# Finishing the adaLN modulation kind by kind, and moving two thirds of layer 0's modulation jobs into the main loop

## The chip, the cores and the metric

The kernel runs on the 8 cores of one Trainium2 chip. Each core handles two of the 16 prompt streams and one of the 8 sample streams, with its own copy of the program and no traffic to the other cores. The metric is device time in microseconds (us) of the slowest core. The core's engines are TensorE (PE in the profile; its weight loads are PEld), VectorE (DVE), ScalarE (ACT), GpSimd (POOL, which here, four tiny constants aside, only issues transfers) and SyncE (SP, which loads and stores the activations).

## The reference

Two layers, each with separate weights, are applied to prompt streams (16 x 4096 x 1024) and to short sample streams (8 x 64 x 1024), in float32. Every layer begins with the modulation, which depends on the stream's conditioning vector `c` alone:

```python
mod = jax.nn.silu(c) @ w_ada + b_ada            # w_ada: 1024 x 6144 for each layer
sh1, sc1, g1, sh2, sc2, g2 = jnp.split(mod, N_MOD, axis=-1)
h = rms_norm(x, norm_mix_g) * (1.0 + sc1[:, None]) + sh1[:, None]
z = h @ w_in                                    # 1024 -> 1536: pool channels a, gates u, values v
...                                             # ya: pooled a through w_pool; yb: u * (W_spatial v + b)
x = x + g1[:, None] * (jnp.concatenate([ya, yb], axis=-1) @ w_out)
h2 = rms_norm(x, norm_ffn_g) * (1.0 + sc2[:, None]) + sh2[:, None]
f = jnp.square(jax.nn.relu(h2 @ w_ff1)) @ w_ff2 # 1024 -> 4096 -> 1024
x = x + g2[:, None] * f
```

A final RMSNorm follows the second layer. The kernel also returns some pooling rows and normalised `v` rows, which play no part here. The six pieces of `mod` are numbered as kinds 0 to 5 below: sh1, sc1, g1, sh2, sc2, g2.

## The kernel before

**Tiling.** A core's tokens are cut into 8 tiles of 1024 positions, each of two sub-tiles of 512, called sA and sB; the last tile carries 64 sample positions as a third, sC. The loop over `TL` runs tile after tile, and for each tile layer 0 and then layer 1. Activations lie feature-major, so that a matmul takes a 128 x 128 block of weights as the stationary operand and 512 positions as the moving one.

**Weights.** No weight matrix stays in SBUF, apart from small ones. Weights come in blocks of 1024 x 512 (or 2048 x 256) numbers, read as float32 and cast to bf16 by the transfer, into a ring of `RING = 5` slots. `acquire` hands out the next block in program order. `release` records the load of the block five places further on into the slot that comes free; POOL issues these loads in that order, and each waits for the last matmul that read its slot. So the load of block number n can't start before block n - 5 is used up, and the order in which the program asks for blocks is the order in which they are loaded.

**Start.** POOL issues five block loads and then three small loads (`WTraw`, `wpool`, `maskb`). `WT` is made from `WTraw` and `maskb`; TensorE's first work, eight small matmuls for the table `Bt`, waits for it, and everything else of TensorE stands behind that in its queue.

**Modulation.** `mod_job(l, j, hb)` takes half a kind: one block of `w_ada` and 32 matmuls of three columns, all of them into the PSUM bank `ps[7]` (`MB`), which nothing else uses. `mod_finish(l)` adds the bias for all six kinds in one VectorE instruction and makes the two scale tables `gm1` and `gm2` in four more. All twelve jobs of layer 0 and their finish stand ahead of the first normalisation. The twelve of layer 1 are spread by `mod_step` over the feed-forward part of tile 0, layer 0: eight in its first half, four in its second.

**Order around the change, in tile 0 and layer 0.** The mixing part takes three blocks (`bA`, `bU`, `bV` of `w_in`) and runs, on TensorE: statistics of sA, `a_groups` sA, statistics of sB, `u_groups` sA, `v_chunks` sA, `a_groups` sB, `spatial` sA, `u_groups` sB, `ya_groups` sA, `v_chunks` sB. Then come two blocks of `w_out` (`bO`) with `o_group` for sA (m = 0 to 3, `spatial` sB, m = 4 to 7, `ya_groups` sB among them) and for sB. Then the feed-forward part, in two halves, with four blocks of `w_ff1` and four of `w_ff2` each. In the second half the last three blocks of `w_ff2` are held together, and both sub-tiles go through them.

**Waits.** The class `Sched` records each operation with the names of what it reads and writes and turns these into semaphore waits. Two consequences matter. A `mod_job` writes the name `("ps", 7)`, so it waits for the VectorE instruction that last read it, a finish. And VectorE works strictly in the recorded order: a finish waits for all that is recorded ahead of it.

The helper lines that the profile names: L251 activations, L255 tensor-tensor, L259 and L260 tensor-scalar, L263 scalar-tensor-tensor, L273 all matmuls, L286 block loads.

Of the kernel before, what the change touches and what calls it, by code (L numbers as in the profile page):

```python
# [16 lines left out]
DEPTH = 2  # L17
# [146 lines left out]
def build_nc():  # L164
# [20 lines left out]
    with ExitStack() as es:  # L185
# [40 lines left out]
        def record(S, plan):  # L226
# [90 lines left out]
            def blk_out(l, i):  # L317
                return acquire(w_out[l, :, i * 512:(i + 1) * 512].rearrange("(k p) n -> p k n", p=128), 8)
# [35 lines left out]
            def mod_job(l, j, hb):  # L354
                c0 = j * 1024 + hb * 512
                slot, blk = acquire(w_ada[l, :, c0:c0 + 512].rearrange("(k p) n -> p k n", p=128), 8)
                mms = []
                for m in range(4):
                    cc = (j * 8 + hb * 4 + m) * 3
                    for k in range(KD):  # L360
                        mms.append((ps[MB][:, cc:cc + 3], blk[:, k, m * 128:(m + 1) * 128], scb[:, k, :],
                                    k == 0, k == KD - 1))
                mm(mms, [("ring", slot), "scb"], [("ps", MB)])
                release((slot, blk))

            def mod_finish(l):
                tt(mod[:, l, :, :], ps[MB][:, 0:144].rearrange("p (j b) -> p j b", b=3),
                   smallp[:, C_BADA + l * 48:C_BADA + (l + 1) * 48].unsqueeze(2).to_broadcast([128, 48, 3]), ALU.add,
                   [("ps", MB), "smallp"], [("mod", l)])
                for (gm, j0, cg) in ((gm1, 8, C_GMIX), (gm2, 32, C_GFFN)):  # L370
                    ts(gm[:, l, :, :], mod[:, l, j0:j0 + 8, :], 1.0, None, ALU.add, None, [("mod", l)], [("gm", l, j0)])
                    tt(gm[:, l, :, :], gm[:, l, :, :],
                       smallp[:, cg + l * 8:cg + (l + 1) * 8].unsqueeze(2).to_broadcast([128, 8, 3]), ALU.mult,
                       [("gm", l, j0), "smallp"], [("gm", l, j0)])

            for j in range(6):
                for hb in range(2):
                    mod_job(0, j, hb)
            mod_finish(0)
            mod_jobs = [(1, j, hb) for j in range(6) for hb in range(2)]  # L380

            def mod_step():
                if mod_jobs:
                    mod_job(*mod_jobs.pop(0))
                    if not mod_jobs:
                        mod_finish(1)

            tiles = []
            for b in range(2):
# [70 lines left out]
            def n_chain(sub, jr, l, which, b):  # L460
                si, s0, sn, xj, q = sub[:5]
                b = sub[5]
                x = xs[xj]
                for k in range(KD):
                    if which == 0:
                        stt(x[:, k, :sn], x[:, k, :sn], col(C_GFIN + k), rs[jr][:, :sn], ALU.mult, ALU.mult,
                            [("x", xj, k), ("rs", jr), "smallp"], [("x", xj, k)])
                    else:
                        gm = gm1 if which == 1 else gm2
                        j0 = 8 if which == 1 else 32  # L470
                        shj = 0 if which == 1 else 24
                        jt = rot("tf", NTF)
                        tt(tf[jt][:, :sn], x[:, k, :sn], rs[jr][:, :sn], ALU.mult, [("x", xj, k), ("rs", jr)], [("tf", jt)],
                           eng="dve")
                        act(h[:, k, s0:s0 + sn], tf[jt][:, :sn], AF.Identity, [("tf", jt), ("gm", l, j0), ("mod", l)],
                            [("h", k, si)], bias=mod[:, l, shj + k, b:b + 1], scale=gm[:, l, k, b:b + 1])

            def n_rest(sub, l, which, b):
# [124 lines left out]
            def spatial(l, sub):  # L603
                si, s0, sn, xj, q = sub[:5]
                cn = min(128, sn)
                nch = sn // cn
                for hh in range(4):
                    bk = rot("bank", NBANK)
                    mm([(ps[bk][:, c * cn:(c + 1) * cn], n_t[0:cn, c, hh * 128:(hh + 1) * 128], WT[0:cn, l * 4 + hh, 0:cn], True, True)
                        for c in range(nch)], [("n", c) for c in range(nch)] + ["WT"], [("ps", bk)], z=True)  # L610
                    jt = rot("tf", NTF)
                    stt(tf[jt][:, :sn].rearrange("p (c t) -> p c t", c=nch),
                        ps[bk][:, :sn].rearrange("p (c t) -> p c t", c=nch), col(C_GV + l * 4 + hh),
                        Bt[:, l * 4 + hh, 0:cn].unsqueeze(1).to_broadcast([128, nch, cn]), ALU.mult, ALU.add,
                        [("ps", bk), "smallp", ("Bt", l)], [("tf", jt)])
                    tt(yab[:, 4 + hh, s0:s0 + sn], tf[jt][:, :sn], u_t[:, hh, s0:s0 + sn], ALU.mult,
                       [("tf", jt), ("u", hh, si)], [("yab", 4 + hh, si)], z=True)

            def o_group(l, b, sub, m, slot, blk):
                si, s0, sn, xj, q = sub[:5]  # L620
                b = sub[5]
                mq = m % 4
                bk = rot("bank", NBANK)
                mm([(ps[bk][:, :sn], blk[:, k, mq * 128:(mq + 1) * 128], yab[:, k, s0:s0 + sn], k == 0, k == KD - 1)
                    for k in range(KD)], [("ring", slot)] + [("yab", k, si) for k in range(KD)], [("ps", bk)], z=True)
                stt(xs[xj][:, m, :sn], ps[bk][:, :sn], mod[:, l, 16 + m, b:b + 1], xs[xj][:, m, :sn],
                    ALU.mult, ALU.add, [("ps", bk), ("mod", l), ("x", xj, m)], [("x", xj, m)])

            def ff1_group(sub, fc, mq, slot, blk):
                si, s0, sn, xj, q = sub[:5]  # L630
# [7 lines left out]
            def ff2_group(l, b, sub, m, mq, slot, blk):  # L638
                si, s0, sn, xj, q = sub[:5]
                b = sub[5]  # L640
                bk = rot("bank", NBANK)
                mm([(ps[bk][:, :sn], blk[:, fc, mq * 128:(mq + 1) * 128], hid[:, fc, s0:s0 + sn], fc == 0, fc == 15)
                    for fc in range(16)], [("ring", slot)] + [("hid", fc, si) for fc in range(16)], [("ps", bk)], z=True)
                stt(xs[xj][:, m, :sn], ps[bk][:, :sn], mod[:, l, 40 + m, b:b + 1], xs[xj][:, m, :sn],
                    ALU.mult, ALU.add, [("ps", bk), ("mod", l), ("x", xj, m)], [("x", xj, m)])

            TL = [(ti, l) for ti in range(len(tiles)) for l in range(DEPTH)]
            first = tile_subs[0][0]
# [3 lines left out]
            for i, (ti, l) in enumerate(TL):  # L652
# [41 lines left out]
                if sB is not None:  # L694
                    a_groups(l, b, t0, is_sample, nsub, sB, *bA)
                    if sC is None:
                        release(bA)
                    spatial(l, sA)
                    if fin_late is not None:
                        fin_chain_def(fin_late)  # L700
                    pooling(l, t0, is_sample, sB)
                    u_groups(sB, *bU)
                    ya_groups(l, sA)
                    vgB = v_chunks(sB, *bV)
                    ln(l, is_sample, sB, vgB)
                    if sC is not None:
                        a_groups(l, b, t0, is_sample, nsub, sC, *bA)
                        release(bA)
                        u_groups(sC, *bU)
                        vgC = v_chunks(sC, *bV)  # L710
                    release(bU)
                    release(bV)
                else:
                    release(bA)
                    release(bU)
                    release(bV)
                    ya_groups(l, sA)
                    spatial(l, sA)
                bO = [blk_out(l, 0), blk_out(l, 1)]
                for m in range(4):  # L720
                    o_group(l, b, sA, m, *bO[0])
# [202 lines left out]
```

How the kernel before makes its waits and increments, by code:

```python
                def body(h):  # L137
                    waited = {}
                    for o in per_eng[eng_name]:
                        for d in o.deps:
                            if (not d.is_dma) and d.eng == "pe" and eng_name == "pe":
                                continue
                            sk, val = d.token
                            if waited.get(sk, 0) >= val:
                                continue
                            waited[sk] = val
                            h.wait_ge(sems[sk], val)
                        ins = o.fn(h) if o.fn is not None else None
                        if _KDEBUG and ins is not None:
                            _KTAGS[str(ins.ins.name)] = o.tag
                        if o.is_dma:
                            ins.then_inc(sems[o.sem], 16)
                        elif o.signal:
                            ins.then_inc(sems[o.eng], 1)
```

## Time and profile before

| | us |
|---|---|
| median of the two timed runs (5666.17 and 6341.59) | 6003.88 |
| the profiled execution, its own time | 5544.68 |
| its span (core 4, the slowest) | 5542.7 |
| spans of all 8 cores | 5510.8 to 5542.7 |
| TensorE matmul busy in that span | 4997.0 (90%) |
| VectorE, ScalarE busy | 2638.5 (48%), 1791.0 (32%) |
| mean granted TensorE clock, core 4 | 0.967 |

Times are counted from the start of the span. A group of matmuls that is merged into one row has its start, its length and the count of its instructions; in square brackets stands the idle time of the engine ahead of it and what ended that. The granted clock is given as a share of 2.4 GHz, so 0.50 is 1.2 GHz. "GB/s" is what the core's transfers wrote: a block counts 1 MB there, and twice that where it is read.

### The profile page before, as it was taken

Reading aid. Unit: us, or ns where it says so; the run is one execution under the profiler, and the core shown is the slowest. Engines: PE = TensorE matmul, PEld = TensorE weight load, DVE = VectorE, ACT = ScalarE, POOL = GpSimd, SP = SyncE. Lnnn points to the kernel's source line nnn. Section 1 sums busy time; section 2 is a strip of 40 time slices with the busy share of each in tenths; the row PEclk is TensorE's granted clock in tenths of the full one; section 3 lists DMA queues with packets and bytes.
Section 4 is the critical chain, followed back from the end, with each engine's and each line's share of the span. In section 5 each row is a group of like instructions: output and inputs, shape, how many; then the busy total and the mean of one; then the engine's idle time right before and its main releaser. Section 6 shows DMA issues by size and latency. Waiting matters only on the chain.

```text
span 5542.7 us, 71923 instructions; the slowest of 8 cores (5510.8 to 5542.7 us)
## 1 busy us (share of the span) xinstructions
PE 4997.0 (90%) x24442; PEld 2293.6 (41%) x24912; DVE 2638.5 (48%) x3967; ACT 1791.0 (32%) x3054; POOL 351.1 (6%) x367
## 2 busy tenths in 40 slices
PE   1899998999889997999979999899988999789798
PEld 0344443444344443444434444344434444344344
DVE  0635446263453636445373544636346363553644
ACT  0513234142432413333242333414233151431422
POOL 1010000000000000000000000000000000000000
PEclk9999999999999998999999999999999999899899
DMA  9596655545455455545455445454546445444343
GB/s 162 75 144 80 76 92 92 77 61 76 84 99 74 64 78 113 72 66 77 69 114 77 68 70 98 85 77 65 74 85 104 70 70 77 84 65 69 50 69 63
DMA packets 543535, 452.02 MB, mean 82 GB/s; under 512 B 9552, under 2 KB 509520, under 8 KB 543184
## 3 DMA queue, kind: packets, MB, share of 16 engines
q0 software_dynamic: 505904, 378.07, 49.4%
q1 hardware_dynamic: 37280, 69.34, 4.2%
q8 instruction: 213, 3.49, 0.3%
q14 instruction: 138, 1.13, 0.1%
HBM read 791.15 MB, written 34.28 MB: 149 GB/s over the span
## 4 chain that ended last, share of the span: by engine, by line
PE 67%; DVE 17%; issue 6%; DMA 5%; ACT 4%; another core or an unknown queue 1%; DVEq 0%; ACTq 0%; POOL 0%; SPq 0%; POOLq 0%
PE ps L273 67%; DVE rs L457 4%; DVE tf L255 3%; DMA xs<-x_fm 3%; DVE xs L263 2%; DVE pa L255 2%; DVE st L572 1%; DVE tf L263 1%; DMA y_fm<-xs 1%; DVE pb L255 1%; DVE Z L260 1%; DMA ring<-w_ada 1%; ACT L251 1%; ACT h L251 1%
## 5 line engine op out<-in xcount | busy, mean ns | idle before, releaser
L273 PE MATMUL ps<-h,ring 128*128 128x512 bf16 (+1 forms) x10669 | 2269.8, 372 | 131.0 <-ACT h L251 77.1
L273 PE MATMUL ps<-Z,ring 128*128 128x512 bf16 (+1 forms) x10654 | 2251.3, 370 | 52.8 <-DVE xs L263 22.2
L273 PEld LDWEIGHTS ps<-h,ring 128*128 128x128 bf16 x10880 | 1025.7, 99 | 1358.4 <-issue 186.2
L273 PEld LDWEIGHTS ps<-Z,ring 128*128 128x128 bf16 x10880 | 1023.7, 98 | 1260.0 <-issue 72.4
L251 ACT ACTIVATE tf<-ps 128x512 f32<-128x512 f32 (+1 forms) x1088 | 607.4, 573 | 1899.7 <-PE ps L273 1869.9
L263 DVE SCALAR_TENSOR_TENSOR xs<-ps,mod,xs 128x512 f32<-128x512 f32 (+1 forms) x816 | 571.5, 721 | 1285.8 <-PE ps L273 1284.8
L255 DVE TENSOR_TENSOR Z<-tf 128x512 bf16<-128x512 f32 (+1 forms) x1088 | 706.6, 664 | 991.0 <-ACT tf L251 990.9
L251 ACT ACTIVATE sq<-xs 128x512 bf16<-128x512 f32 x640 | 355.0, 623 | 600.2 <-DVE xs L263 507.2
L286 POOL DMA_DIRECT2D ring<-w_ff x256 | 258.2, 1009 | 3819.6 <-PE ps L273 3806.2
L251 ACT ACTIVATE h<-tf,mod,gm 128x512 bf16<-128x512 f32 (+1 forms) x544 | 379.1, 779 | 306.4 <-DVE tf L255 306.4
L457 DVE RECIPROCAL rs<-rs 128x512 f32<-128x512 f32 (+1 forms) x78 | 247.5, 3173 | 161.2 <-ACT rs L251 161.2
L255 DVE TENSOR_TENSOR tf<-xs,rs 128x512 f32<-128x512 f32 (+1 forms) x544 | 319.8, 659 | 8.7 <-DVE rs L457 0.5
L273 PE MATMUL ps<-ring,h 128*128 128x512 bf16 (+1 forms) x1009 | 238.5, 389 | 12.0 <-ACT Z L251 9.9
L251 ACT ACT_TABLE_LOAD x84 | 107.8, 1283 | 379.1 <-DVE mv L574 229.7
L273 PE MATMUL ps<-sq,ones 128*128 128x512 bf16 x638 | 177.3, 402 | 54.1 <-ACT sq L251 48.5
L273 PE MATMUL ps<-WT,Z 128*128 128x128 bf16 x520 | 48.0, 263 | 160.3 <-DVE Z L260 93.2
L273 PEld LDWEIGHTS ps<-ring,h 128*128 128x128 bf16 (+1 forms) x1040 | 103.1, 100 | 139.6 <-issue 25.0
L251 ACT ACTIVATE Z<-ps,smallp_sb 128x512 bf16<-128x512 f32 (+1 forms) x136 | 79.2, 668 | 168.2 <-PE ps L273 168.2
L273 PEld LDWEIGHTS ps<-sq,ones 128*128 128x128 bf16 x640 | 63.1, 99 | 158.1 <-issue 97.0
L273 PEld LDWEIGHTS ps<-WT,Z 128*128 128x128 bf16 x520 | 41.3, 119 | 175.4 <-issue 174.7
L572 DVE BATCH_NORM_STATS2 st<-vg 128x6 f32<-128x512 f32 (+1 forms) x130 | 90.1, 693 | 34.4 <-ACT vg L251 34.1
L251 ACT ACTIVATE rs<-ps 128x512 f32<-128x512 f32 (+1 forms) x78 | 44.6, 572 | 189.8 <-PE ps L273 189.7
(59 smaller groups left out, 1167.5 us busy)
## 6 DMA issues: line engine op xcount, KB each, us to landing
ring<-w_ff POOLq DMA_DIRECT2D x256, 1024.0 KB, 9.7
ring<-w_in POOLq DMA_DIRECT2D x48, 1024.0 KB, 9.2
xs<-x_fm SPq DMA_DIRECT2D x16, 2048.0 KB, 19.9
ring<-w_out POOLq DMA_DIRECT2D x32, 1024.0 KB, 16.5
y_fm<-xs SPq DMA_DIRECT2D x16, 2048.0 KB, 9.8
ring<-w_ada POOLq DMA_DIRECT2D x24, 1024.0 KB, 20.6
tf<-bsrow SPq DMA_DIRECT2D x2, 256.0 KB, 9.1
WTraw<-wspT POOLq DMA_DIRECT2D x1, 256.0 KB, 60.4
```

Of the source, the lines that this page charges most:

```text
L251: return OP("act", lambda e: e.activation(out=out, in_=in_, func=func, bias=bias, scale=scale), reads, writes, z)
L255: return OP(eng, lambda e: e.tensor_tensor(out=out, in0=in0, in1=in1, op=op), reads, writes, z)
L260: return OP(eng, lambda e: e.tensor_scalar(out, in0, s1, s2, op0, op1), reads, writes, z)
L263: return OP(eng, lambda e: e.scalar_tensor_tensor(out=out, in0=in0, scalar=scalar, in1=in1, op0=op0, op1=op1), reads, writes, z)
L273: ins = e.matmul(o_, l_, r_, start=st_, stop=sp_)
L286: S.op("pool", lambda e: e.dma_start(out=dst, in_=src), writes=[("ring", slot)], sem=("ring", slot))
L457: OP("dve", lambda e: e.reciprocal(out=rs[jr][:, :sn], in_=rs[jr][:, :sn]), [("rs", jr)], [("rs", jr)])
L572: OP("dve", (lambda j_, c_, cn_: lambda e: e.bn_stats(st6[0:cn_, c_, :], vg[j_][0:cn_, :]))(j, c, cn), [("vg", j)], [("st6", c)])
```

## The change

The finish is split: `mod_finish_kind(l, j)` adds the bias of one kind, and makes `gm1` behind kind 1 and `gm2` behind kind 4. The names that readers wait for become `("mod", l, j)`, one for each kind. `mod_jobs` holds all 24 jobs of both layers, and `mod_step` does the next one, with the finish behind every second. Four steps (kinds 0 and 1 of layer 0) stay at the start, six (kinds 2, 3 and 4) go between the release of `bV` and the request for `bO` in tile 0, layer 0, and the other fourteen (kind 5 of layer 0, all of layer 1) follow at the places where layer 1's twelve stood. These places are not edited. They hold eight steps in the first half of the feed-forward part and four in the second; two more are now done in the second half, behind the first block of `w_ff2`, by a call and a loop that had found the list empty.

```diff
-            def mod_finish(l):
-                tt(mod[:, l, :, :], ps[MB][:, 0:144].rearrange("p (j b) -> p j b", b=3),
...
-                   [("ps", MB), "smallp"], [("mod", l)])
...
-            for j in range(6):
-                for hb in range(2):
-                    mod_job(0, j, hb)
-            mod_finish(0)
-            mod_jobs = [(1, j, hb) for j in range(6) for hb in range(2)]
+            def mod_finish_kind(l, j):
+                tt(mod[:, l, j * 8:(j + 1) * 8, :], ps[MB][:, j * 24:(j + 1) * 24].rearrange("p (j b) -> p j b", b=3),
...
+                   ALU.add, [("ps", MB), "smallp"], [("mod", l, j)])
+                for (gm, jj, cg) in ((gm1, 1, C_GMIX), (gm2, 4, C_GFFN)):
+                    if j == jj:
+                        ts(gm[:, l, :, :], mod[:, l, j * 8:(j + 1) * 8, :], 1.0, None, ALU.add, None, [("mod", l, j)], [("gm", l, j * 8)])
...
+            mod_jobs = [(l_, j_, hb_) for l_ in range(DEPTH) for j_ in range(6) for hb_ in range(2)]
 
             def mod_step():
                 if mod_jobs:
-                    mod_job(*mod_jobs.pop(0))
-                    if not mod_jobs:
-                        mod_finish(1)
+                    l_, j_, hb_ = mod_jobs.pop(0)
+                    mod_job(l_, j_, hb_)
+                    if hb_ == 1:
+                        mod_finish_kind(l_, j_)
+
+            for _ in range(4):
+                mod_step()
...
                     release(bV)
                     ya_groups(l, sA)
                     spatial(l, sA)
+                if ti == 0 and l == 0:
+                    for _ in range(6):
+                        mod_step()
                 bO = [blk_out(l, 0), blk_out(l, 1)]
```

The other edits change `("mod", l)` to the one kind that is read: 0 or 3 in `n_chain`, 2 in `o_group`, 5 in `ff2_group`.

## Rows read from the trace of the kernel before

**Rows 1.** The page, the chain that ended last: shares of the span.

```profile
PE 67%; DVE 17%; issue 6%; DMA 5%; ACT 4%; another core or an unknown queue 1%; DVEq 0%; ACTq 0%; POOL 0%; SPq 0%; POOLq 0%
```

**Rows 2.** Timeline of PE, the start: start, length, operation, count, [idle before <- releaser].

```profile
71.79 1.01 PE L273 MATMUL ps<-WT,ones 128*128 128x128 bf16 x8 [71.79 <-DVE WT L255]
72.59 4.45 PE L273 MATMUL ps<-scb,ring 128*128 128x3 bf16 x160
86.90 0.99 PE L273 MATMUL ps<-scb,ring 128*128 128x3 bf16 x32 [9.86 <-DMA ring<-w_ada]
...
99.38 0.99 PE L273 MATMUL ps<-scb,ring 128*128 128x3 bf16 x32 [5.44 <-DMA ring<-w_ada]
...
126.83 0.99 PE L273 MATMUL ps<-scb,ring 128*128 128x3 bf16 x32 [5.42 <-DMA ring<-w_ada]
128.06 3.17 PE L273 MATMUL ps<-sq,ones 128*128 128x512 bf16 x7 [0.24 <-issue]
143.45 9.38 PE L273 MATMUL ps<-h,ring 128*128 128x512 bf16 x32 [12.21 <-ACT h L251]
```

**Rows 3.** Timeline of all engines, the start: the others.

```profile
1.56 4.51 POOL L286 DMA_DIRECT2D ring<-w_ada  x5 [0.86 <-POOLq L165]
...
28.47 4.26 ACT L251 ACTIVATE sq<-xs 128x512 bf16<-128x512 f32 x8 [13.80 <-DMA xs<-x_fm]
70.95 0.69 DVE L255 TENSOR_TENSOR WT<-WTraw,maskb 128x1024 bf16<-128x1024 bf16 x1 [69.63 <-DMA maskb<-maskt]
...
72.55 3.33 DVE L263 SCALAR_TENSOR_TENSOR Bt<-ps,smallp_sb,tf 128x128 f32<-128x128 f32 x8 [0.91 <-PE ps L273]
...
74.19 4.41 POOL L286 DMA_DIRECT2D ring<-w_ada  x5 [66.50 <-PE ps L273]
```

**Rows 4.** Timeline of PE, the mixing part of tile 0, layer 0.

```profile
154.39 7.07 PE L273 MATMUL ps<-h,ring 128*128 128x512 bf16 x31
...
183.41 1.86 PE L273 MATMUL ps<-WT,Z 128*128 128x128 bf16 x16 [7.22 <-DVE a_sub L267]
185.50 8.65 PE L273 MATMUL ps<-h,ring 128*128 128x512 bf16 x31 [0.22 <-ACT a_sub L251]
...
201.75 7.07 PE L273 MATMUL ps<-Z,ring 128*128 128x512 bf16 x32
...
237.54 3.61 PE L273 MATMUL ps<-h,ring 128*128 128x512 bf16 x16 [0.58 <-ACT h L251]
```

**Rows 5.** Timeline of POOL: loads into the slots of bA, bU, bV, and later.

```profile
176.74 0.87 POOL L286 DMA_DIRECT2D ring<-w_ff  x1 [47.48 <-PE ps L273]
194.69 0.87 POOL L286 DMA_DIRECT2D ring<-w_ff  x1 [17.08 <-PE ps L273]
202.80 0.88 POOL L286 DMA_DIRECT2D ring<-w_ada  x1 [7.24 <-PE ps L273]
...
417.16 1.15 POOL L286 DMA_DIRECT2D ring<-w_ff  x1 [12.62 <-PE ps L273]
```

**Rows 6.** Transfers issued in 1.0 to 8 us: count, size, median us to landing.

```profile
ring<-w_ada POOLq DMA_DIRECT2D x5, 1024.0 KB, 47.4
```

**Rows 7.** The same, issued in 176 to 178 us.

```profile
ring<-w_ff POOLq DMA_DIRECT2D x1, 1024.0 KB, 9.0
```

**Rows 8.** The same, issued in 417 to 420 us.

```profile
ring<-w_ff POOLq DMA_DIRECT2D x1, 1024.0 KB, 19.8
```

**Rows 9.** Timeline of DVE: the bias of all kinds; the end of sB's layer norm.

```profile
127.93 0.31 DVE L255 TENSOR_TENSOR mod<-ps,smallp_sb 128x144 f32<-128x144 f32 x1 [52.05 <-PE ps L273]
...
208.07 1.92 DVE L260 TENSOR_SCALAR Z<-vg,mv,sd 128x512 bf16<-128x512 f32 x4
```

**Rows 10.** Stretches: length, busy of PE, PEld, DVE, ACT, POOL; granted clock, DMA share, GB/s.

```profile
143.00:148.00 5.00, 4.55 (x11) 1.66 (x12) 0.00 (x0) 4.94 (x10) 0.00 (x0) 0.50 1.15 160
183.40:188.00 4.60, 4.37 (x22) 2.70 (x24) 2.22 (x4) 2.02 (x4) 0.00 (x0) 0.50 0.40 67
201.75:224.71 22.96, 19.40 (x99) 8.98 (x100) 17.58 (x31) 8.76 (x15) 0.88 (x1) 1.00 0.35 54
418.00:432.00 14.00, 13.40 (x61) 6.18 (x64) 3.40 (x8) 1.26 (x2) 1.17 (x2) 1.00 1.25 147
```

**Rows 11.** Timeline of PE: behind the last modulation job, the second half's w_ff2.

```profile
418.49 41.60 PE L273 MATMUL ps<-Z,ring 128*128 128x512 bf16 x188 [1.39 <-DVE gm L259]
```

More of the change, by code:

```diff
@@ L364, in mod_job @@
                 release((slot, blk))
-            def mod_finish(l):
-                tt(mod[:, l, :, :], ps[MB][:, 0:144].rearrange("p (j b) -> p j b", b=3),
-                   smallp[:, C_BADA + l * 48:C_BADA + (l + 1) * 48].unsqueeze(2).to_broadcast([128, 48, 3]), ALU.add,
-                   [("ps", MB), "smallp"], [("mod", l)])
[L370 to L374, printed above, removed]
-            for j in range(6):
-                for hb in range(2):
-                    mod_job(0, j, hb)
-            mod_finish(0)
-            mod_jobs = [(1, j, hb) for j in range(6) for hb in range(2)]
+            def mod_finish_kind(l, j):
+                tt(mod[:, l, j * 8:(j + 1) * 8, :], ps[MB][:, j * 24:(j + 1) * 24].rearrange("p (j b) -> p j b", b=3),
+                   smallp[:, C_BADA + l * 48 + j * 8:C_BADA + l * 48 + (j + 1) * 8].unsqueeze(2).to_broadcast([128, 8, 3]),
+                   ALU.add, [("ps", MB), "smallp"], [("mod", l, j)])
+                for (gm, jj, cg) in ((gm1, 1, C_GMIX), (gm2, 4, C_GFFN)):
+                    if j == jj:
+                        ts(gm[:, l, :, :], mod[:, l, j * 8:(j + 1) * 8, :], 1.0, None, ALU.add, None, [("mod", l, j)], [("gm", l, j * 8)])
+                        tt(gm[:, l, :, :], gm[:, l, :, :],
+                           smallp[:, cg + l * 8:cg + (l + 1) * 8].unsqueeze(2).to_broadcast([128, 8, 3]), ALU.mult,
+                           [("gm", l, j * 8), "smallp"], [("gm", l, j * 8)])
+            mod_jobs = [(l_, j_, hb_) for l_ in range(DEPTH) for j_ in range(6) for hb_ in range(2)]
             def mod_step():
                 if mod_jobs:
-                    mod_job(*mod_jobs.pop(0))
-                    if not mod_jobs:
-                        mod_finish(1)
+                    l_, j_, hb_ = mod_jobs.pop(0)
[4 more added lines that the diff above has]
+                mod_step()
             tiles = []
@@ L474, in n_chain @@
                            eng="dve")
-                        act(h[:, k, s0:s0 + sn], tf[jt][:, :sn], AF.Identity, [("tf", jt), ("gm", l, j0), ("mod", l)],
+                        act(h[:, k, s0:s0 + sn], tf[jt][:, :sn], AF.Identity, [("tf", jt), ("gm", l, j0), ("mod", l, 0 if which == 1 else 3)],
                             [("h", k, si)], bias=mod[:, l, shj + k, b:b + 1], scale=gm[:, l, k, b:b + 1])
@@ L626, in o_group @@
                 stt(xs[xj][:, m, :sn], ps[bk][:, :sn], mod[:, l, 16 + m, b:b + 1], xs[xj][:, m, :sn],
-                    ALU.mult, ALU.add, [("ps", bk), ("mod", l), ("x", xj, m)], [("x", xj, m)])
+                    ALU.mult, ALU.add, [("ps", bk), ("mod", l, 2), ("x", xj, m)], [("x", xj, m)])
             def ff1_group(sub, fc, mq, slot, blk):
@@ L644, in ff2_group @@
                 stt(xs[xj][:, m, :sn], ps[bk][:, :sn], mod[:, l, 40 + m, b:b + 1], xs[xj][:, m, :sn],
-                    ALU.mult, ALU.add, [("ps", bk), ("mod", l), ("x", xj, m)], [("x", xj, m)])
+                    ALU.mult, ALU.add, [("ps", bk), ("mod", l, 5), ("x", xj, m)], [("x", xj, m)])
             TL = [(ti, l) for ti in range(len(tiles)) for l in range(DEPTH)]
```

## Prediction

> **What bounds the kernel now.** I read the chain that ended last first: TensorE has 67% of it and transfers 5% [rows 1], so over the whole span matmuls set the pace, and an edit that doesn't touch their number can only win where TensorE stands still. The timeline of TensorE then shows where that is. It waits 71.79 us for `WT`, works off five modulation jobs at once (160 matmuls in 4.45 us, 0.89 us a job), and then takes seven more, each of 0.99 us behind 5 to 10 us of waiting for its block; only at 128.06 come the first statistics, and at 143.45 the first projection [rows 2]. From 86.90 to 126.83 lie six blocks: 39.93 / 6 = 6.66 us a block. That is the pace of the transfers with all cores loading. The squares that the statistics need are ready by 28.47 + 4.26 = 32.7 us, and `WT` at 71.6 [rows 3]: nothing but the modulation holds the statistics between 72.6 and 128. That hole is what the change goes for.
>
> **Part 1, the start: 49.7 us earlier.** Eight jobs leave it. Jobs 0 and 1 end at 72.59 + 2 x 0.89 = 74.4. The finish of kind 0 stands on VectorE behind eight instructions for `Bt`, until 72.55 + 3.33 = 75.9 [rows 3]; for its length I take the 0.31 us of the instruction for all six kinds [rows 9], surely the upper bound. Jobs 2 and 3 write the same bank and wait for it: 76.2 + 2 x 0.99 = 78.2. The statistics need neither finish and start at 78.4 in place of 128.06. The first projection needs `bA`, now the fifth of the blocks loaded at once; before, the fifth had landed by the time it was wanted, as 160 matmuls without a break show [rows 2]. `bU` and `bV` take the places of the first two blocks reloaded at 74.19 [rows 3], so land near 87 and 93; `u_groups` needs the first at 154.39 - 49.7 = 104.7 [rows 4]. Cover: 17 us. If it were gone, the pace of 6.66 us is what a late block costs.
>
> **Part 2, six jobs in front of `bO`: a new stall of 26 us.** Everything up to the end of `v_chunks` sB should move as a whole, from 201.75 [rows 4] to 152.05. Here `o_group` used to start without a wait, its blocks long there. Now the order of blocks is `bA bU bV m4 m5 m6 m7 m8 m9 bO0 bO1`, and each load waits for the block five places earlier. m4 and m5 were loaded early. m6, m7, m8 take the slots of `bA`, `bU`, `bV`, whose reloads were issued at 176.74, 194.69 and 202.80 [rows 5], so now at 127.0, 145.0 and 153.1. A block loaded alone lands in 9.0 us [rows 7]: m6 at 136, m7 at 154, in good time. But m8, m9 (slot of m4, used up at 153.0) and `bO0` (slot of m5, 154.0) are issued together. The same case stood at 74.19: the third block was used at 99.38, 25.2 us after the first issue [rows 2, 3]. So `bO0` lands at 153.1 + 25.2 = 178.3, and `o_group` starts then. Gain left here: 201.75 - 178.3 = **23.4 us** of the 49.7. `bO1`, one place on, is wanted some 8 us later and lands about 6.7 later; the `w_ff1` blocks behind it are wanted 36 us later [rows 4].
>
> A second chain runs beside it. The finish of kind 2 waits on VectorE behind sB's layer norm, which ends at 208.07 + 1.92 [rows 9], now 160.3, and job m6 waits for that finish. Queued behind m6 are m7 to m9 and `o_group`: were all blocks there at once, `o_group` would start at about 165. That is the lower bound of this part (gain 36.7). The upper one comes from the slowest loads in the trace, the first five with a median of 47.4 us to landing [rows 6]: taken as the third's, `bO0` lands at 200.5, gain 1.2. I take 25.2, since at 47.4 the activations and small tables shared the engines, which nothing does here.
>
> **Part 3, what the stall changes behind it.** Between 201.75 and 224.71 TensorE was idle 22.96 - 19.40 = 3.6 us [rows 10], waiting for a VectorE that was still in sB's layer norm. After the stall VectorE has caught up; I take 3.0 us gained (bounds 0 and 3.6). Against it, the clock: after idle stretches TensorE ran at 0.50 (143 to 148 us, and 183.4 to 188) [rows 10], and the group after the 7.22 us gap took 8.65 us where as many take 7.07, the one after 12.21 us took 9.38 [rows 2, 4]. So `o_group` should start at 1.2 GHz: 9.38 - 7.07 = 2.3 us lost (bounds 0 and 2.3; four short jobs in the stall could in principle hold the clock, but seven statistics behind just such jobs took 3.17 us, 0.45 each [rows 2], twice the 0.22 of later groups [rows 4]).
>
> The Trainium skill, TensorE: Matmul & The Clock Gate, section on oscillation, speaks against the change here: groups separated by waits for transfers start cold each time. By that rule the loss of 2.3 us stands, without it 0; the rows just named agree with it.
>
> **Part 4, the end of layer 0: 3.5 us.** The first half keeps its eight steps and the order of its blocks, so its loads and matmuls keep their distances. The second half had four and gets six: two blocks go into the queue behind the first `w_ff2` block. Two jobs cost 1.8 us of TensorE. Transfers are saturated there (share 1.25) [rows 10]. The last `w_ff2` block was issued at 417.16 and landed 19.8 us later, at 437.0 [rows 5, 8]; with two blocks ahead of it, 13.3 later: 450.3 (on the old scale). TensorE wants it behind eight groups of 16 matmuls, at 0.22 us each (41.60 / 188) [rows 11]: 418.49 + 27.6 = 446.1, with the two jobs 447.9. So it is 2.4 us late; 1.8 + 2.4 = 4.2. Bounds: 1.8, if the queue has more slack than that, and 1.8 + 13.3 = 15.1, if it has none. Back comes some of the 1.39 us that TensorE waited behind layer 1's finish [rows 11], since only the finish of kind 4 stands there now: 0.7. VectorE gets ten more instructions than before, under 0.31 us each; the feed-forward part hides them, as VectorE is idle for three quarters of its stretch from 418 to 432 [rows 10]. Without that cover they cost 3 us.
>
> **The sum.** 5544.7 (the profiled execution: span 5542.7 and 2.0 around it) - 23.4 - 3.0 + 2.3 + 4.2 - 0.7 = **5524.1**, 0.4% down. With all bounds together: 5544.7 - 36.7 - 3.6 + 1.8 - 0.7 = 5505 at best, 5544.7 - 1.2 + 2.3 + 15.1 = 5561 at worst. Later tiles use the same code, and each waits for the one before it through the ring and the activations, so what is left of the shift should reach the end. The two timed runs shown (median 6003.88) both stand above the profiled execution, by 121 and 797 us, more than any term here; the forecast is for an execution like the profiled one.
>
> The Trainium skill, DMA: Bandwidth & Descriptors, Specifications, gives 358 GB/s for a core where two share a memory; an estimate from that is 5.9 us for the 2.10 MB that a block reads, and the sum would come out about 2 us lower. The trace's 6.66 us decides.
>
> **Rivals.**
> 1. *The loads are no limit*: `o_group` starts when the finish of kind 2 lets it, at 165. Time: about 5505 to 5510. For it: a block alone takes 9.0 us. Against it: three stand in a row. 10%.
> 2. *The finishes become waits*: every job after a finish waits for VectorE, in seven places of the feed-forward part. At 1.39 us each [rows 11], 9.7 for seven in place of the 0.7 left in the sum: about 5533. Against it: VectorE is rarely behind there. 10%.
> 3. *The other side, slower*: six loads in a row in front of a matmul that needs the last of them. The place is the wait of `o_group` for `bO0`. The other terms sum to +2.8, so it decides at 201.75 - 2.8 = 199, a landing 46 us after the issue at 153.1, some 15 us a block. At the first loads' 47.4 us [rows 6] the time is 5546, up to 5561 with the end of layer 0. Against it: 6.66 a block in every later stretch. 7%.
> 4. *It does not do what it says*: the shift is eaten up before the end, because something else sets when layer 1 or tile 1 starts. Then 5545. The chain shows no such thing [rows 1]. 5%.
>
> My forecast has 68%, and its own range is 5510 to 5538. For 8 in 10, I go down to 5500 (rival 1 and a scatter of a few us) and up to 5645: that takes in rivals 2 to 4, and the lower of the timed runs, 5666, less the same 21 us. A measurement of this kernel tells about 2% (111 us) from no change. No term comes near that: the whole hole at the start is 56 us, and 2% slower would need some 50 us for each of three loads. So faster 0.03, same 0.93, slower 0.04.
>
> **What would show it.** In the changed profile the first statistics stand at 78 us and the first projection at 94; TensorE does a few modulation jobs near 152 to 172, the later ones behind waits for `w_ada`, and `o_group` starts at 175 to 182 behind a wait for `w_out`, at a granted clock of 0.5; the feed-forward part begins at about 213 in place of 237.54; three `w_ff2` groups wait up to some us for their blocks. The prediction is wrong if `o_group` waits for VectorE and not for a block, if it starts after 199, if a block takes much over 7 us there, or if the shift at 400 us isn't the shift at the end.

## The result and the profile after

The changed kernel takes 5505.99 us (median of 11 runs), its profiled execution 5505.3 us with a span of 5503.3 us. Against the kernel before, the ratio is **0.9934**, with a 95% interval of 0.992 to 0.9949: a gain of 28 to 44 us, some 36, where 21 were forecast. Ratios here, and the single times given beside them, are of executions in which neither half of the chip ran at a lower clock (spread_bx apart); the medians over all runs (5898.43 for the kernel before) hold such runs too, and spread_a's profile is of one (its cores 0 to 3).

The page of the kernel after: the span, TensorE's line of part 1, and the chain that ended last, by engine and by line.

```profile
span 5503.3 us, 72393 instructions; the slowest of 8 cores (5488.7 to 5503.3 us)
...
PE 5022.7 (91%) x24912; PEld 2293.9 (42%) x24912; DVE 2640.7 (48%) x3977; ACT 1795.0 (33%) x3054; POOL 351.3 (6%) x367
...
PE 67%; DVE 17%; issue 5%; DMA 5%; ACT 4%; another core or an unknown queue 1%; DVEq 0%; ACTq 0%; POOL 0%; SPq 0%; POOLq 0%
PE ps L273 67%; DVE rs L458 4%; DVE tf L255 2%; DMA xs<-x_fm 2%; DVE xs L263 2%; DVE pa L255 2%; DVE st L573 1%; DVE tf L263 1%; DVE pb L255 1%; DMA y_fm<-xs 1%; ACT h L251 1%; DVE Z L260 1%; ACT L251 1%; ACT rs L251 1%
```

The shares of the engines are those of [rows 1], but for "issue", which had 6%. The row by line of the kernel before:

```profile
PE ps L273 67%; DVE rs L457 4%; DVE tf L255 3%; DMA xs<-x_fm 3%; DVE xs L263 2%; DVE pa L255 2%; DVE st L572 1%; DVE tf L263 1%; DMA y_fm<-xs 1%; DVE pb L255 1%; DVE Z L260 1%; DMA ring<-w_ada 1%; ACT L251 1%; ACT h L251 1%
```

The loads of x (`xs<-x_fm`) had 3% of the chain before and have 2% now. On both pages the median time from their issue to landing stands as well, 19.9 us before and 18.6 now, and that of the stores of y (`y_fm<-xs`), 9.8 and 8.3. No more of what the prediction missed is to be seen there.

The timeline of TensorE in the kernel after, from the start to the feed-forward part of tile 0, layer 0, on core 3, now the slowest.

```profile
75.29 1.01 PE L273 MATMUL ps<-WT,ones 128*128 128x128 bf16 x8 [75.29 <-DVE WT L255]
76.09 1.89 PE L273 MATMUL ps<-scb,ring 128*128 128x3 bf16 x64
79.62 1.84 PE L273 MATMUL ps<-scb,ring 128*128 128x3 bf16 x64 [1.64 <-DVE mod L255]
81.33 3.57 PE L273 MATMUL ps<-sq,ones 128*128 128x512 bf16 x8
97.13 9.70 PE L273 MATMUL ps<-h,ring 128*128 128x512 bf16 x32 [12.23 <-ACT h L251]
...
154.24 1.76 PE L273 MATMUL ps<-scb,ring 128*128 128x3 bf16 x64
164.25 1.85 PE L273 MATMUL ps<-scb,ring 128*128 128x3 bf16 x64 [8.26 <-DVE mod L255]
166.66 0.99 PE L273 MATMUL ps<-scb,ring 128*128 128x3 bf16 x32 [0.56 <-DMA ring<-w_ada]
173.62 0.99 PE L273 MATMUL ps<-scb,ring 128*128 128x3 bf16 x32 [5.97 <-DMA ring<-w_ada]
180.19 9.14 PE L273 MATMUL ps<-Z,ring 128*128 128x512 bf16 x32 [5.57 <-DMA ring<-w_out]
...
215.12 3.61 PE L273 MATMUL ps<-h,ring 128*128 128x512 bf16 x16 [0.60 <-ACT h L251]
```

The first statistics stand at 81.33 in place of 128.06, six us behind `WT`, as the sum had it (on this core `WT` itself came 3.5 us later than in [rows 2]). Then the new stall, built as forecast: two jobs at 154, a wait of 8.26 us for the finish of kind 2 on VectorE, two jobs that wait for blocks, and `o_group` waiting 5.57 us for its own block until 180.19 (forecast: 178.3). The feed-forward part begins at 215.12 (forecast: about 213). On core 4, for which the sum was made, `o_group` starts at 174.3. Over all cores it starts at 172.5 to 180.2, which is 17.3 to 28.9 us earlier than on the same core before and 23.0 on the mean; 23.4 were forecast.

The loads of m8 and m9 and of the first block of `w_out`, on POOL in the kernel after.

```profile
154.95 1.75 POOL L286 DMA_DIRECT2D ring<-w_ada  x2 [6.89 <-PE ps L273]
156.68 0.89 POOL L286 DMA_DIRECT2D ring<-w_out  x1
```

From 154.95 to the use of the third block at 180.19 are 25.24 us; the prediction took 25.2 from the same pattern at the start. What follows the stall, in two stretches of the kernel after (length; busy time of PE, PEld, DVE, ACT, POOL; granted clock, DMA share, GB/s):

```profile
180.19:184.70 4.51, 4.51 (x12) 1.65 (x13) 0.75 (x1) 0.00 (x0) 0.00 (x0) 0.53 1.17 170
180.19:203.00 22.81, 21.98 (x104) 9.89 (x105) 12.45 (x18) 6.58 (x12) 0.00 (x0) 0.91 1.14 155
```

`o_group` starts at a clock of 0.53, and idle time in the 23 us behind is 22.81 - 21.98 = 0.8 us, where it was 3.6 [rows 10]. Both terms are as forecast: the 35.79 us from `o_group` to the feed-forward part became 34.93.

So tile 0 went as worked out, and yet the end is 39.4 us earlier (5542.7 to 5503.3), not 21. To see where the rest came from I followed one instruction through all cores: VectorE's 80 long reciprocals, one for each normalisation of a sub-tile, which both kernels have in the same order. The last of the 8 cores, in us:

| reciprocal of | before | after | earlier by |
|---|---|---|---|
| the first normalisation | 133.3 | 87.0 | 46.3 |
| sB, in front of the feed-forward part, layer 0 | 243.7 | 221.3 | 22.4 |
| sA, in front of layer 1 | 462.6 | 445.3 | 17.3 |
| sA of tile 1, layer 0 | 789.0 | 771.3 | 17.7 |
| sB of the last tile, layer 0 | 4793.1 | 4754.6 | 38.5 |

Out of layer 0 come 17 us. The other 21 arise between the last two rows, in code that the change does not touch. Inside a tile the distance between the two kernels changes by at most 1.2 us; it grows by 1.7 to 5.5 us at each of the seven tile changes, where x for sB of the next tile is loaded into the buffer that y of sA has just left. The chain of both kernels on core 4 at the first of them (start, length, what), the kernel before first:

```profile
789.15 9.72 DMA y_fm<-xs
798.94 22.98 DMA xs<-x_fm
```

```profile
766.71 19.41 DMA xs<-x_fm
```

The store of y ahead of the second took 7.30 us.

And the waits of ScalarE's squares for x, in all seven (us in total, times, longest): core 4 before, then core 3 after.

```profile
ACT sq L251 <- DMA xs<-x_fm: 76.4, 7, 13.1
```

```profile
ACT sq L251 <- DMA xs<-x_fm: 52.8, 7, 8.4
```

The difference is 23.6 us on the slowest core, which is about what was to be explained. The transfers have the same size and the same place in the program. Before, the eight cores waited 53 to 78 us; after, all of them 50 to 54. What also differs is when neighbouring cores come to the tile change. Here are the reciprocals of sA of tile 1 on cores 4 and 5, which start within 0.2 us of the store of y above; two lines of VectorE's timeline, first of the kernel before:

```profile
788.98 3.35 DVE L457 RECIPROCAL rs<-rs 128x512 f32<-128x512 f32 x1
...
788.53 3.34 DVE L457 RECIPROCAL rs<-rs 128x512 f32<-128x512 f32 x1
```

and of the kernel after:

```profile
759.17 3.34 DVE L458 RECIPROCAL rs<-rs 128x512 f32<-128x512 f32 x1
...
767.76 3.34 DVE L458 RECIPROCAL rs<-rs 128x512 f32<-128x512 f32 x1
```

Cores 4 and 5 arrived 0.5 us apart before and 8.6 us apart after. For the pairs (0, 1), (2, 3), (4, 5), (6, 7) the distances were 7.1, 4.8, 0.5, 5.4 us before and 8.7, 10.9, 8.6, 12.8 after. The single times scatter differently too: from 5531 to 5551 us before, from 5503 to 5506 after.

**The theories.** Theory 1: the two cores of a pair get in each other's way when they exchange y for x at the same time, and the change gains 21 us by pushing them apart. Theory 2: that is an accident of these executions, and the extra gain lies elsewhere (the split finishes, the clock, a cheaper stall). The Trainium skill, HBM Reference, Specifications, says that two cores share one memory and its bandwidth; that the neighbours by number are such two is what the traces suggest, and which shared part is at work no run here shows.

### The profile page after: what moved, and what is told of

Same layout as the page of the kernel before. It is cut to its first block, busy times and chain, and to the rows that moved or that the text cites. A ratio compares the mean times of both kernels' runs of the same rounds, so it can differ in the third digit from the quotient of the medians.

```text
span 5503.3 us, 72393 instructions; the slowest of 8 cores (5488.7 to 5503.3 us)
## 1 busy us (share of the span) xinstructions
PE 5022.7 (91%) x24912; PEld 2293.9 (42%) x24912; DVE 2640.7 (48%) x3977; ACT 1795.0 (33%) x3054; POOL 351.3 (6%) x367
## 4 chain that ended last, share of the span: by engine, by line
PE 67%; DVE 17%; issue 5%; DMA 5%; ACT 4%; another core or an unknown queue 1%; DVEq 0%; ACTq 0%; POOL 0%; SPq 0%; POOLq 0%
PE ps L273 67%; DVE rs L458 4%; DVE tf L255 2%; DMA xs<-x_fm 2%; DVE xs L263 2%; DVE pa L255 2%; DVE st L573 1%; DVE tf L263 1%; DVE pb L255 1%; DMA y_fm<-xs 1%; ACT h L251 1%; DVE Z L260 1%; ACT L251 1%; ACT rs L251 1%
## 5 line engine op out<-in xcount | busy, mean ns | idle before, releaser
L273 PE MATMUL ps<-ring,h 128*128 128x512 bf16 (+1 forms) x1040 | 238.1, 386 | 10.6 <-ACT Z L251 10.1
## 6 DMA issues: line engine op xcount, KB each, us to landing
xs<-x_fm SPq DMA_DIRECT2D x16, 2048.0 KB, 18.6
```

What stands on the lines that cost most here:

```text
L273: ins = e.matmul(o_, l_, r_, start=st_, stop=sp_)
```

## The experiments

**split_only: the finishes alone.** All twelve jobs of layer 0 stay at the start, with a finish behind every kind.

```diff
-            for _ in range(4):
+            for _ in range(12):
                 mod_step()
...
-                if ti == 0 and l == 0:
-                    for _ in range(6):
-                        mod_step()
                 bO = [blk_out(l, 0), blk_out(l, 1)]
```

> The finish is split by kind, but all twelve jobs of layer 0 stay at the start. My theory (the move of the jobs alone gives the gain): within 0.2% of the kernel before, ratio 0.998 to 1.002; first statistics near 128 to 131 us. Rival (the split finishes themselves save waits): ratio near 0.993.

Measured: ratio 0.9966, interval 0.9915 to 1.0016, so no difference that can be told from none; its five fastest runs, 5531 to 5547, lie among those of the kernel before (5528 to 5554 on that chip, and one of 5598). The interval holds the rival's 0.993 too, so the trace decides: the last core comes to the reciprocal of sA of tile 1 at 789.7, against 789.0 before. The split by itself buys nothing there, though it adds waits: TensorE's timeline of this kernel, on core 7, has

```profile
72.31 1.84 PE L273 MATMUL ps<-scb,ring 128*128 128x3 bf16 x64 [1.64 <-DVE mod L255]
74.59 0.99 PE L273 MATMUL ps<-scb,ring 128*128 128x3 bf16 x32 [0.44 <-DVE mod L255]
```

and from there to the first statistics only waits for blocks. It is useful in another way: here pair (4, 5) happened to run 8.1 us apart, and its waits for x were 56.5 and 53.4 us, while pair (6, 7), whose distance went from 6.1 to 2.2, waited 70.9 and 73.7.

**nostall: the six blocks left out.** Kinds 2, 3 and 4 of layer 0 are finished from the sums of kinds 0 and 1; their six blocks are neither loaded nor multiplied.

```diff
+                jp = {2: 0, 3: 0, 4: 1}.get(j, j) if l == 0 else j
...
-                    mod_job(l_, j_, hb_)
+                    if not (l_ == 0 and j_ in (2, 3, 4)):
+                        mod_job(l_, j_, hb_)
```

> The changed kernel with the six jobs in front of w_out left out: kinds 2, 3 and 4 of layer 0 are finished from the sums of kinds 0 and 1, so the six blocks are neither loaded nor multiplied. My theory (the stall there costs about 26 us): out projection starts near 155 instead of 180, feed-forward part near 188 instead of 215, time about 5478, ratio 0.988 to 0.990. Rival (VectorE, not the blocks, holds that place, or the later stretches take the 26 us back): ratio above 0.992.

Measured: 5481.86 and 5485.60, 22 us below the changed kernel; the ratio to the kernel before, 0.9857, has an interval of 0.9588 to 1.0126, so the trace has to decide. TensorE on core 2:

```profile
150.29 7.07 PE L273 MATMUL ps<-Z,ring 128*128 128x512 bf16 x32
...
187.36 3.61 PE L273 MATMUL ps<-h,ring 128*128 128x512 bf16 x16 [0.58 <-ACT h L251]
```

`o_group` starts without a wait and takes 7.07 us, as in [rows 4], where the changed kernel takes 9.14. The last core's second feed-forward reciprocal stands at 195.3, against 221.3: 26.0 us, the price that the prediction had put on the stall.

**spread_a: all computed, the stall avoided.** Ring slots are handed out in the order in which they come free, so the six jobs can stand between blocks that are held, in three pairs.

```diff
-                j = slot_idx[b[0]] + RING
-                assert j == bstate["next_load"], "blocks must be released in acquisition order"
+                j = bstate["next_load"]
                 if j < len(plan):
-                    rec_load(j, *plan[j])
+                    rec_load(j, b[0], *plan[j])
...
                     u_groups(sA, *bU)
+                    if ti == 0 and l == 0:
+                        mod_step()
+                        mod_step()
...
                         release(bA)
+                    if ti == 0 and l == 0:
+                        mod_step()
+                        mod_step()
...
                     ya_groups(l, sA)
+                    if ti == 0 and l == 0:
+                        mod_step()
+                        mod_step()
                     vgB = v_chunks(sB, *bV)
```

> The changed kernel with ring slots handed out in the order in which they come free, and the six jobs in three pairs: behind u_groups sA, behind a_groups sB, behind ya_groups sA. All is computed. My theory (three loads in a row behind one another are the stall): no wait for a block over 2 us in the mixing part, out projection near 158, time about 5480, ratio 0.988 to 0.991. Rival (the finishes on VectorE become the wait, with pooling in front of them): ratio 0.992 or above, with waits of TensorE for mod of 5 us or more.

Measured: one time, 5485.03, and no interval; cores 4 to 7 of the profiled execution span 5467 to 5479. TensorE on core 5:

```profile
111.08 1.76 PE L273 MATMUL ps<-scb,ring 128*128 128x3 bf16 x64
...
129.71 0.99 PE L273 MATMUL ps<-scb,ring 128*128 128x3 bf16 x32 [2.25 <-DMA ring<-w_ada]
133.54 1.86 PE L273 MATMUL ps<-WT,Z 128*128 128x128 bf16 x16 [2.84 <-DVE a_sub L267]
...
153.37 7.07 PE L273 MATMUL ps<-Z,ring 128*128 128x512 bf16 x32
...
188.49 3.61 PE L273 MATMUL ps<-h,ring 128*128 128x512 bf16 x16 [0.60 <-ACT h L251]
```

One wait of 2.25 us for a block is left (none over 2 was expected), and it falls into the gap in front of `spatial` sA that was there anyhow (7.22 us in [rows 4], 2.84 now). The feed-forward part starts at 188, as in nostall, with nothing left out.

**dummy2: more work to push the pairs apart.** The kernel before, with two more jobs at the place where the changed kernel has its two extra ones.

```diff
+            mod_extra = []
...
-                    if not mod_jobs:
+                    if not mod_jobs and not mod_extra:
                         mod_finish(1)
+                        mod_extra.append(1)
+                        mod_jobs.extend([(1, 5, 0), (1, 5, 1)])
```

> The kernel before, with two more jobs in the second feed-forward half of tile 0, layer 0 (behind the first w_ff2 block, where the changed kernel has its two): they load a w_ada block each and compute a kind that is not read again. Theory 1 (the two cores of a pair share a memory; the two extra blocks push them 8 to 12 us apart, and the seven waits for x at the tile changes become shorter for both): distance 8 us or more in each pair behind layer 0, waits for x down from 53 to 78 us to about 52 on every core, ratio 0.995 to 0.998 although there is more work. Theory 2 (the extra gain of the changed kernel has nothing to do with the distance): two blocks and two jobs more cost 3 to 5 us, ratio 1.000 to 1.001, and the waits for x stay as spread as before.

Measured: the profiled execution took 5531.8 us, in the lower part of the kernel before on that chip (5528 to 5554); there is no ratio with an interval, so by time alone this is inconclusive. The trace is not. Behind layer 0 the pairs were 10.1, 11.1, 7.0 and 10.6 us apart (8 or more was expected), where this kernel's own distances in front of the extra blocks were 5.1, 2.4, 2.2 and 7.6. The waits for x fell to 50 to 57 us on every core; core 4:

```profile
ACT sq L251 <- DMA xs<-x_fm: 53.6, 7, 8.9
```

From the reciprocal of sA of tile 1 to that of sB of the last tile the last core took 3981.6 us, against 4004.1 before and 3983.3 in the changed kernel. So two useless blocks bring 22.5 us there. They cost more than I had put down: the last core comes to tile 1 at 799.7 in place of 789.0, and only 1.7 of these 10.7 us stood already in front of the feed-forward part. The late core of a pair pays, as it also does in the changed kernel; TensorE of core 3 here, behind the two jobs:

```profile
436.15 1.75 PE L273 MATMUL ps<-scb,ring 128*128 128x3 bf16 x64
440.16 20.10 PE L273 MATMUL ps<-Z,ring 128*128 128x512 bf16 x79 [2.26 <-DMA ring<-w_ff]
```

**spread_b: the opposite, without the two extra blocks.** As spread_a, with kind 5 of layer 0 done in the out projection of sB, so that the second feed-forward half holds four jobs again.

```diff
                         if m == 1:
                             n_rest(sA, l, 2, b)
+                        if m == 3 and ti == 0 and l == 0:
+                            mod_step()
+                            mod_step()
```

> As spread_a (ring slots in the order in which they come free, six jobs in three pairs), and kind 5 of layer 0 in the out projection of sB, so that the second feed-forward half holds four jobs as in the kernel before and the two extra blocks are gone. Theory 1 (distance): the two cores of a pair stay 3 to 6 us apart behind layer 0, the slowest core comes out of layer 0 some 8 us earlier than in spread_a, but the waits for x rise to 60 to 78 us a core and take that back and more: 5480 to 5495. Theory 2 (distance doesn't matter): waits for x as in spread_a, about 53, and a time about 5472 to 5476.

Measured: one time, 5487.79, though its last core leaves layer 0 at 417.4, earlier than any other kernel so far. The pairs came out 5.1, 7.4, 6.9 and 4.1 us apart. Cores 4 and 6, of a wide and of a narrow pair:

```profile
ACT sq L251 <- DMA xs<-x_fm: 55.8, 7, 9.3
...
ACT sq L251 <- DMA xs<-x_fm: 65.5, 7, 10.4
```

The wide pairs waited 51.5 to 55.8, the narrow ones 62.5 to 66.9: within one execution, on both halves of the chip. What the missing blocks saved went into the waits for x, as theory 1 had it.

Taken together, six kernels (before, after, split_only, nostall, dummy2, spread_b) with 7 tile changes and 8 cores each give 336 values for the time from the reciprocal of sA of a tile to that of its sB, between which the wait for x lies. The distance is that of the two cores of a pair at the first of these reciprocals:

| distance in the pair, us | mean, us | number |
|---|---|---|
| under 2 | 41.6 | 2 |
| 2 to 4 | 40.5 | 16 |
| 4 to 6 | 39.4 | 54 |
| 6 to 8 | 38.1 | 42 |
| 8 and more | 37.0 | 222 |

The correlation of this time with the distance to the other core of the pair is -0.82; with the distance to the nearest core of the same half that isn't the partner it is -0.04. It isn't a difference between kernels alone: within the execution of the kernel before it is -0.89, within spread_b -0.87, within split_only -0.81 (in the other three no distance is under 7). The difference lies in the transfers themselves: from issue to landing, the store of y and the load of x that follows it take 27.0 us together, on the mean, at 8 us and more, and 30.6 at 2 to 4. Seven changes by some 3 us are the missing 21.

**before_nox and after_nox: x not loaded.** In both kernels the loads of x behind the first three bring one part of eight; the other seven are left out, and what lies in the buffer stays.

```diff
+                kn = KD if q < 3 else 1
-                S.op("sp", lambda e: e.dma_start(out=xs[j][:, :, 0:sn], in_=x_fm[:, :, gg:gg + sn]),
+                S.op("sp", lambda e: e.dma_start(out=xs[j][:, 0:kn, 0:sn], in_=x_fm[:, 0:kn, gg:gg + sn]),
```

> The kernel before with only the first of eight parts of x loaded for sub-tiles 3 to 15 (the other seven parts keep what lies in the buffer, so later tiles compute on wrong values): the waits for x at the tile changes should nearly go. Theory 1 (distance in a pair sets these waits, and they are the extra gain): this is 40 to 60 us faster than the kernel before, and the changed kernel with the same cut is only 15 to 24 us faster than this one, as the shift in tile 0 says. Theory 2 (the extra gain lies elsewhere): the gap between the two cut kernels stays at 34 to 40 us.

> The changed kernel with the same cut of the loads of x (sub-tiles 3 to 15 load one part of eight, later tiles compute on wrong values). Theory 1: its waits for x were about 52 us a core and mostly go, so it gains 25 to 45 us, less than the kernel before does by the same cut; gap to the cut kernel before 15 to 24 us. Theory 2: it gains as much as the kernel before, gap 34 to 40 us.

Measured: 5475.63 and 5479.48 for the one (ratio 0.9886, interval 0.9853 to 0.9919), 5454.01 to 5457.41 for the other (0.9846, 0.982 to 0.9871). The gap is some 22 us, not 36, and from sA of tile 1 to sB of the last tile both take the same: 3931.1 and 3932.3 us. With the waits for x gone, the change is worth what it has gained when tile 1 begins, 23.0 us here. Each kernel gained more by the cut than expected: 69 us, by the profiled executions, for 40 to 60, and 51 for 25 to 45.

**before_x, after_x: the waits taken away with all computed.** Each load of x and store of y is cut into four, so that the first part of x can come in while the last part of y still leaves.

```diff
-                S.op("sp", lambda e: e.dma_start(out=xs[j][:, :, 0:sn], in_=x_fm[:, :, gg:gg + sn]),
-                     writes=[("x", j, k) for k in range(KD)], sem=("xld", j))
+                for p in range(4):
+                    ka, kb = p * KD // 4, (p + 1) * KD // 4
+                    S.op("sp", (lambda ka, kb: lambda e: e.dma_start(out=xs[j][:, ka:kb, 0:sn], in_=x_fm[:, ka:kb, gg:gg + sn]))(ka, kb),
+                         writes=[("x", j, k) for k in range(ka, kb)], sem=("xld", j, p))
...
```

> The kernel before with the loads of x and the stores of y cut into four parts each; nothing else changed, all is computed. Theory 1 (the waits for x depend on the distance in a pair, and are what the changed kernel gained beyond tile 0): they vanish at any distance, 5465 to 5478, ratio 0.985 to 0.990. Theory 2: as much as any kernel gains by it, so 36 us above the changed kernel with the same cut.

> The changed kernel with the loads of x and the stores of y cut into four parts each. Theory 1: 5446 to 5456, so that the change is worth only 15 to 24 us between the two kernels with cut loads, which is what it gains in tile 0. Theory 2: 34 to 40 us.

Measured: 5465.86 to 5469.11 (ratio 0.9819, interval 0.9672 to 0.9966) and 5440.21 to 5441.49 (0.9772, 0.9507 to 1.0036). The gap of 26 us is a little above what I expected, as after_x lies below its 5446 to 5456, and far below 36; in these two profiled executions the last core came to sA of tile 1 at 789.5 and 764.4, 25.1 us apart, so again next to nothing was added behind it. The stretch from there to sB of the last tile takes 3931.3 and 3929.6 us, with pairs 2.8 to 7.9 us apart, and of the sixteen cores one alone still lists waits for x, 3.1 us in all: the distance matters only through that wait.

**spread_x and spread_bx: both gains together.** spread_a and spread_b with the cut transfers.

> spread_a with each load of x and each store of y cut into four parts of two feature blocks, so that the first part can be loaded and squared while the rest is still stored. Theory 1 (the waits for x at seven tile changes are on the path that sets the end): they fall from about 53 us to under 25 us a core and the time by 20 to 40 us, to 5440 to 5465, ratio 0.982 to 0.987. Rival (they only hide another wait, on the reciprocal or on the statistics): time as spread_a, 5480 to 5485, ratio 0.990.

> spread_b with the cut loads of x and stores of y. In spread_b the two extra blocks at the end of layer 0 are gone, which cost the later core of a pair 5 to 10 us, but the distance that they make was worth more. Theory 1: with no waits for x left the distance is worth nothing, and the two blocks are a plain cost: 3 to 9 us faster than spread_x, 5416 to 5422, ratio 0.977 to 0.979. Theory 2 (spread_b is slower in itself): 5427 to 5432, 3 to 7 us above spread_x.

Measured for spread_x: 5424.50 to 5425.38, ratio **0.9791**, interval 0.9766 to 0.9816, which beats both kernels: 80 us below the changed one, and 60 below spread_a, where 20 to 40 were expected. Its cores 0 to 3 (span, mean granted clock):

```profile
core 0: 5420.6 us, clock 0.973
core 1: 5408.1 us, clock 0.974
core 2: 5408.2 us, clock 0.975
core 3: 5422.7 us, clock 0.972
```

For spread_bx there are 5418.50, 5438.28 and 5452.60, with a ratio of 0.9764 and an interval of 0.9601 to 0.9926, so by time it can't be told from spread_x. In the two longer ones one pair of cores had a granted clock of 0.963 to 0.968, against 0.972 to 0.974 for the others. Where all four cores of a half had the higher clock, the slowest of them spans 5414.0 to 5416.8 us, and 5419.7 to 5424.5 in spread_x. That agrees with theory 1 (without waits for x the two extra blocks are a plain cost), but it doesn't settle how many us they cost.

## Why the prediction was right and wrong

- **Part 1, the start: right.** 49.7 us were forecast for core 4; the reciprocal of the first normalisation came 53.2 earlier on that core and 46.3 on the last one. The cores differ in both kernels: this reciprocal stands at 125.9 to 133.3 before and at 79.8 to 87.0 after. What sets that spread was not looked into.
- **Part 2, the stall: right in place, cause and size.** Three loads in a row, 25.24 us against 25.2, and nostall prices the whole at 26.0. Rival 1 (the loads are no limit) is out: `o_group` waited for `w_out`, although its figure, 5505 to 5510, happens to hold the result.
- **Part 3: right.** The clock took 9.14 - 7.07 = 2.1 us (forecast 2.3), the caught-up VectorE gave back 2.7 (forecast 3.0).
- **Part 4: near in size, wrong in kind.** The last core lost 22.4 - 17.3 = 5.1 us there, and the mean core 2.4, where 3.5 were forecast. The late block itself was well put: core 3 waits 2.27 us for it, 2.4 were worked out (128 matmuls at the 0.22 us named there would be 28.3 us and not 27.6, and so 1.7). Left out was the clock behind that wait: 0.56 for 3.7 us on core 3, where core 2, which did not wait, has 1.00 for the same group. And the cost isn't shared: the early cores of the pairs lost nothing (29.2 earlier in front of it on core 0, 29.3 behind), and the late ones lost up to 10 (core 7: 21.4, then 11.4). I had worked with one queue, not with two cores that compete.
- **The sum: wrong, at the step that carries it to the end.** "Later tiles use the same code, and each waits for the one before it ... so what is left of the shift should reach the end": it didn't stay what it was, it grew from 17 us to 39. The same instructions ran in the later tiles, but not at the same distance between the two cores of a pair, and so the seven waits for x cost 52.8 instead of 76.4 us on the slowest core. The sum had no term for them. The loads of x had their 3% in the chain of the page before, and one core's trace can't show a distance; the eight cores of that trace, side by side, could have raised the question, as they waited 53 to 78 us for the same loads.
- **Rival 2 (finishes as waits)** had 6.7 to 8.3 us at one place, inside the stall, where the blocks came later still, and 1.64 at the start. In the feed-forward part, where it put seven waits, no core of the changed kernel lists one, and the 1.39 of [rows 11] are gone. **Rival 3 (slower loads)** did not come; the pace held. **Rival 4** had the right step and the wrong sign: it asked only whether the shift could be lost behind tile 0, not whether it could grow.
- The time, 5506, lies inside the range of 5500 to 5645, near its lower end, and below the likeliest case's own range of 5510 to 5538. That it equals the lower end of the sum, 5505, is luck: no term lay at its bound, and the rest came from waits that the sum didn't hold. Below 2% either way was right.

## What to carry to other kernels

Where a ring is loaded in program order, a run of short jobs puts as many loads in a row in front of the next matmul: count the blocks that can only be issued when the run begins, and put the jobs where the ring has time, between blocks that are held, if the slots can come free in any order. When a program runs on all cores, an edit also changes how far apart neighbouring cores run, and every later transfer that both do at once is then dearer or cheaper; so compare the same instruction on all cores before a shift is carried unchanged to the end. A wait that depends on such a distance is best removed at its source: here, storing and loading in parts took away the seven waits, all but 3.1 us of them on one core, and was worth about twice the change itself.

## What the runs showed of the hardware that was not expected

- Storing 2 MB of y and then loading 2 MB of x took 27.0 us on the mean when the other core of the pair came to it 8 us or more earlier or later, and 30.6 when it came 2 to 4 us apart; the distance to the other cores of the same half shows no effect (correlation -0.04).
- Such a distance can grow: in the feed-forward part of the changed kernel, where the DMA share was 1.26 to 1.34 around the two extra jobs (cores 2 and 3), only the late core of each pair waited for blocks (at the last wait 1.4 to 2.4 us; 2.3 for `w_ff2` on core 3, nothing on core 2), and pairs that were 2.7 to 5.7 us apart left layer 0 8.6 to 12.8 us apart.
- TensorE's clock: behind the stall, with four short jobs in it, it was granted 0.53 for 4.5 us. Without the stall, where the jobs are left out (nostall) or stand among long matmuls (spread_a), the same group ran in 7.07 us. Behind waits of 2.3 and 2.4 us for a block (cores 3 and 7 of the changed kernel) the granted clock was 0.56 and 0.50 for 3.7 and 3.9 us.
